# Two more places for a weight stream, and half-row rings in the second norm of a decoder layer

**Profile.** One profiled execution on the slowest core, in us unless ns is written; L12 is line 12 of the kernel. 1 busy time (PEld: TensorE's weight loads), 2 busy tenths in 40 slices (PEclk: granted clock), 3 DMA queues, 4 the chain that ended last, 5 costly groups with the idle time before them and its releaser, 6 DMA issues.

```text
span 588.8 us, 6957 instructions; the slowest of 8 cores (580.6 to 588.8 us)
## 1 busy us (share of the span) xinstructions
PE 566.4 (96%) x2852; PEld 417.3 (71%) x2852; DVE 328.2 (56%) x529; ACT 179.3 (30%) x276; POOL 24.0 (4%) x32
## 2 busy tenths in 40 slices
PE   6899999999999999999999999999999998799995
PEld 4888888887888878888888888899696442333332
DVE  2798894797576685666576774775406511200001
ACT  4332631223123212323223251476117760110011
POOL 0100000000000000000000000433000000100001
PEclk9999999999999999999999999999999999888887
DMA  8999839575667669292754421351799999999990
GB/s 220 332 336 326 295 129 298 188 215 214 194 225 242 232 233 303 72 321 108 214 214 175 147 107 72 151 198 82 234 333 344 345 347 345 333 334 345 345 339 18
DMA packets 28433, 139.90 MB, mean 238 GB/s; under 512 B 4337, under 2 KB 4721, under 8 KB 18418
## 3 DMA queue, kind: packets, MB, share of 16 engines
q1 hardware_dynamic: 28112, 139.34, 69.8%
q10 hardware_dynamic: 290, 0.13, 0.1%
HBM read 139.19 MB, written 0.26 MB: 237 GB/s over the span
## 4 chain that ended last, share of the span: by engine, by line
PE 85%; DMA 5%; DVE 4%; ACT 3%; issue 1%; POOL 1%; POOLq 0%; ACTq 0%; DVEq 0%
PE bank L1200 30%; PE bank L1362 17%; PE bank L1219 16%; PE bank L1285 7%; PE bank L1327 4%; DMA f_raw_gu<-in_gu 3%; PE bank L1355 2%; PE bank L1237 2%; DMA identF<-in_ident 1%; PE bank L1251 1%; PE bank L1299 1%; PE bank L1467 1%; DVE minus_max L1095 1%; ACT f_hi_gu L358 1%; DVE h_own L1155 1%
## 5 line engine op out<-in xcount | busy, mean ns | idle before, releaser
L1200 PE MATMUL bank<-u_hi,f_hi_gu 128*128 128x512 f32 x288 | 112.0, 389 | 0.0
L1200 PE MATMUL bank<-u_hi,f_lo_gu 128*128 128x512 f32 x288 | 112.0, 389 | 0.0
L1200 PE MATMUL bank<-u_lo,f_hi_gu 128*128 128x512 f32 x288 | 112.0, 389 | 0.0
L1362 PE MATMUL bank<-stream_slot,u_own 128*64 128x512 f32 (+1 forms) x288 | 69.7, 639 | 1.0 <-DVE u_own L1174 1.0
L914 DVE SCALAR_TENSOR_TENSOR hT<-bank,gate,hT 128x512 f32<-128x512 f32 x80 | 57.3, 746 | 23.6 <-PE bank L1219 23.6
L1200 PEld LDWEIGHTS bank<-u_hi,f_hi_gu 128*128 128x128 f32 x288 | 54.1, 188 | 11.3
L1200 PEld LDWEIGHTS bank<-u_lo,f_hi_gu 128*128 128x128 f32 x288 | 54.1, 188 | 11.2
L1200 PEld LDWEIGHTS bank<-u_hi,f_lo_gu 128*128 128x128 f32 x288 | 54.1, 188 | 11.2
L1219 PE MATMUL bank<-f_hid_hi,f_hi_dn 128*128 128x512 f32 x144 | 56.5, 392 | 1.6 <-DVE hT L914 1.5
L1219 PE MATMUL bank<-f_hid_lo,f_hi_dn 128*128 128x512 f32 x144 | 56.1, 389 | 0.0
L1219 PE MATMUL bank<-f_hid_hi,f_lo_dn 128*128 128x512 f32 x144 | 56.0, 389 | 0.0
(11 more groups left out here) (237 smaller groups left out, 774.6 us busy)
## 6 DMA issues: line engine op xcount, KB each, us to landing
stream_slot<-in_stream SPq DMA_DIRECT2D x57, 1024.0 KB, 14.7
ada_ring<-in_w_ada SPq DMA_DIRECT2D x36, 512.0 KB, 11.6
ada_extra<-in_w_ada SPq DMA_DIRECT2D x36, 512.0 KB, 11.8
f_raw_gu<-in_gu SPq DMA_DIRECT2D x18, 1024.0 KB, 7.4
f_raw_dn<-in_dn SPq DMA_DIRECT2D x18, 512.0 KB, 6.1
f_raw_first<-in_gu_first SPq DMA_DIRECT2D x8, 512.0 KB, 16.7
hT<-in_xT SPq DMA_DIRECT2D x4, 512.0 KB, 8.2
k_w_raw<-in_wk SPq DMA_DIRECT2D x1, 1536.0 KB, 10.3
```

Source lines behind the costliest of these rows:

```text
L1200: mm = M(out, w, x, start=(kt == 0 and j == 0), stop=(kt == DT - 1 and j == 2))
L1362: mm = M(out[h * OWN:(h + 1) * OWN, 0:n], x, w[:, h * n:(h + 1) * n], start=first, stop=last, skip_group_check=True)
```

**Old kernel.**

- median of 3 runs: 591.03 us
- the profiled execution: its time, and the span of its slowest core (2): 590.62 us, 588.8 us
- spans of the 8 cores: 580.6 to 588.8 us
- core 5: span, mean granted TensorE clock: 587.8 us, 0.984
- core 2: span, mean granted TensorE clock: 588.8 us, 0.970
- core 2, busy share: TensorE, VectorE, ScalarE, GpSimd: 96%, 56%, 30%, 4%
- core 2: bytes moved, mean rate: 139.90 MB, 238 GB/s

**Task.**

```python
def rms_norm(x, g):
    xf = x.astype(jnp.float32)
    y = xf * lax.rsqrt(jnp.mean(xf * xf, axis=-1, keepdims=True) + RMS_EPS)
    return y.astype(x.dtype) * g

def modulate(h, g, shift, scale):
    return rms_norm(h, g) * (1.0 + scale[:, None, :]) + shift[:, None, :]

def swiglu(u, wg, wu, wd):
    return (jax.nn.silu(u @ wg) * (u @ wu)) @ wd

def hybrid_mixer(u, w_in, ...):
    proj = u @ w_in
    q_n, kv_c, kv_s, kv_w, g_n, q_s, kv_b, g_m = split_cols(proj, IN_SIZES)
    y_a = nsa_attention(q_n, kv_c, kv_s, kv_w, g_n, ...)   # compressed, selected, window keys
    y_b = swa_sink_attention(q_s, kv_b, sinks)
    gate_a, gate_b = g_m[..., :D_MODEL], g_m[..., D_MODEL:]
    merged = jax.nn.sigmoid(gate_a) * (y_a @ w_up_a) + jax.nn.sigmoid(gate_b) * (y_b @ w_up_b)
    return merged @ w_out

def reference(...):
    h = x
    for l in range(DEPTH):
        mod = jax.nn.silu(c) @ w_ada[l] + b_ada[l]
        sh1, sc1, gt1, sh2, sc2, gt2, sh3, sc3, gt3 = jnp.split(mod, 9, axis=-1)
        u = modulate(h, g_ffn1[l], sh1, sc1)
        h = h + FFN_RES * gt1[:, None, :] * swiglu(u, w1_gate[l], w1_up[l], w1_down[l])
        u = modulate(h, g_mix[l], sh2, sc2)
        h = h + gt2[:, None, :] * hybrid_mixer(u, ...)
        u = modulate(h, g_ffn2[l], sh3, sc3)
        h = h + FFN_RES * gt3[:, None, :] * swiglu(u, w2_gate[l], w2_up[l], w2_down[l])
    return rms_norm(h, g_final)
```

**Change tried.** Two places (14 and 15, at 206 and 214 KB) are added; the scratch that the program reserves for descriptors is set to 1,024 bytes with them. They take the first two blocks of the stream, and their loads are issued within group `GLAST - 1`, ahead of that group's own down-projection weights. The other places follow in the old order, and a block now goes into the place of the one 16 before it. The rings `xn` and `u32` of the second norm hold half rows (1 KB) and lie at 124 to 130 KB; their index runs on over both halves. Place 0 now waits only for what the load of the last group's down-projection weights waited for. Places 6 and 7 (106 to 122 KB) share nothing with the norm any more, and their loads wait for no more than those of places 4 and 5: the end of the last down projection. The two sets of semaphores of the own-token norms become one set with counts that run on; this changes no order.

```diff
 SLOT = 2048
-SLOTS = 14
+SLOTS = 16
+EARLY = [14, 15]
+DMA_SCRATCH = 1024
...
-PLACE, FREED_BY = list(range(8)) + [8, 9], [0] * 10
+PLACE, FREED_BY = EARLY + list(range(10)), [0] * (len(EARLY) + 10)
...
-    k.norm2 = norm_buffers(k, 2, sq=142, total=122, xn=(124, 126, 128), u32=(110, 112, 118), ss=(2, 6), bc=(3, 7))
+    k.norm2 = norm_buffers(k, 2, sq=142, total=122, xn=(124, 125, 126), u32=(127, 128, 129), ss=(2, 6), bc=(3, 7))
...
-              for j, kb in enumerate((74, 82, 90, 98, 58, 66, 106, 114, 150, 182, 158, 190, 166, 174))]
+              for j, kb in enumerate((74, 82, 90, 98, 58, 66, 106, 114, 150, 182, 158, 190, 166, 174, 206, 214))]
...
-    s.xn = [at(f"xn{n}_{j}", [P, T], F32, kb) for j, kb in enumerate(xn)]
-    s.u32 = [at(f"u32_{n}_{j}", [P, T], F32, kb) for j, kb in enumerate(u32)]
+    s.xn = [at(f"xn{n}_{j}", [P, HT], F32, kb) for j, kb in enumerate(xn)]
+    s.u32 = [at(f"u32_{n}_{j}", [P, HT], F32, kb) for j, kb in enumerate(u32)]
...
-def norm_xn(k, s, eng, builder, rms, t, half=None):
-    if t >= 3:
-        eng.wait_ge(s.s_u32, (half or 0) * DT + t - 2)
-    cols = tokens_of(half)
-    builder.tensor_tensor(s.xn[t % 3][:, cols], k.hT[:, t, cols], rms, ALU.mult).then_inc(s.s_xn, 1)
-
-
-def norm_low(k, s, eng, builder, t, half=None):
-    eng.wait_ge(s.s_u32, (half or 0) * DT + t + 1)
-    cols = tokens_of(half)
-    builder.tensor_tensor(k.ul[:, t, cols], s.u32[t % 3][:, cols], k.uh[:, t, cols].bitcast(F32), ALU.subtract)\
+def norm_xn(k, s, eng, builder, rms, t, half):
+    i, cols = half * DT + t, tokens_of(half)
+    if i >= 3:
+        eng.wait_ge(s.s_u32, i - 2)
+    builder.tensor_tensor(s.xn[i % 3][:, :], k.hT[:, t, cols], rms, ALU.mult).then_inc(s.s_xn, 1)
+
+
+def norm_low(k, s, eng, builder, t, half):
+    i, cols = half * DT + t, tokens_of(half)
+    eng.wait_ge(s.s_u32, i + 1)
+    builder.tensor_tensor(k.ul[:, t, cols], s.u32[i % 3][:, :], k.uh[:, t, cols].bitcast(F32), ALU.subtract)\
         .then_inc(s.s_ul, 1)
 
 
-def norm_scalar_modulate(k, s, act, A, B, t, half=None):
-    cols, h = tokens_of(half), half or 0
-    act.wait_ge(s.s_xn, h * DT + t + 1)
-    k.nc.scalar.activation(k.uh[:, t, cols], s.xn[t % 3][:, cols], ACT.Identity, bias=B[:, t:t + 1],
+def norm_scalar_modulate(k, s, act, A, B, t, half):
+    i, cols = half * DT + t, tokens_of(half)
+    act.wait_ge(s.s_xn, i + 1)
+    k.nc.scalar.activation(k.uh[:, t, cols], s.xn[i % 3][:, :], ACT.Identity, bias=B[:, t:t + 1],
                            scale=A[:, t:t + 1]).then_inc(s.s_uh, 1)
-    if t >= 3:
-        act.wait_ge(s.s_ul, h * DT + t - 2)
-    k.nc.scalar.activation(s.u32[t % 3][:, cols], s.xn[t % 3][:, cols], ACT.Identity, bias=B[:, t:t + 1],
+    if i >= 3:
+        act.wait_ge(s.s_ul, i - 2)
+    k.nc.scalar.activation(s.u32[i % 3][:, :], s.xn[i % 3][:, :], ACT.Identity, bias=B[:, t:t + 1],
                            scale=A[:, t:t + 1]).then_inc(s.s_u32, 1)
 
 
...
+                def load_place(i):
+                    j = PLACE[i]
+                    sp.dma_start(k.slot[j][:, :], a.stream[i]).then_inc(s_slot[j], 16)
...
+                    elif g == GLAST - 1:
+                        for i in range(len(EARLY)):
+                            load_place(i)
                     load_dn(g)
...
-                for i, name in enumerate(STREAM):
+                for i in range(len(EARLY), len(STREAM)):
                     j = PLACE[i]
                     if FREED_BY[i]:
                         sp.wait_ge(s_used, FREED_BY[i])
-                    elif j == 0:
+                    elif j == 1:
                         sp.wait_ge(s_up[1], GROUPS)
                     elif j == 2:
                         sp.wait_ge(s_dn_mm, DT * GLAST)
                     elif j == 4:
                         sp.wait_ge(s_dn_mm, DT * GROUPS + DT)
-                    elif j == 6:
-                        sp.wait_ge(n2.s_ul, 2 * DT)
-                        sp.wait_ge(s_uo, DT)
                     elif j == 8:
                         sp.wait_ge(s_k, 2)
                     elif j == 10:
@@ -582,7 +582,7 @@
                     elif j == 12:
                         sp.wait_ge(s_k, KTS)
                         sp.wait_ge(s_v, QT)
-                    sp.dma_start(k.slot[j][:, :], a.stream[i]).then_inc(s_slot[j], 16)
+                    load_place(i)
...
-                    G.tensor_copy(k.uo[:, t], n2.u32[t % 3][:, OWN0:T]).then_inc(s_uo, 1)
+                    G.tensor_copy(k.uo[:, t], n2.u32[(DT + t) % 3][:, OWN0 - HT:]).then_inc(s_uo, 1)
...
-    nc = bacc.Bacc("TRN2", target_bir_lowering=False, num_devices=CORES)
+    nc = bacc.Bacc("TRN2", target_bir_lowering=False, num_devices=CORES,
+                   dynamic_dma_scratch_size=DMA_SCRATCH)
```

**Effect.** The kernel now needs 1.3% less time.

The ratio of the times is 0.987 (95% interval 0.984 to 0.990): 590.88 us become 583.2 us (590.88 x 0.987). It rests on three of the six executions of the changed kernel (582.14, 583.34 and 584.16 us); in the other three (598.87, 599.87 and 636.64 us) one to three pairs of cores were at a low clock, and these are left out. None of the kernel before's four timed executions took over 591.76 us, so over all timed executions the median rose, from 590.88 to 599.37 us. The profiled execution of after is the one of 598.87 us, so its profile has to be read by core.

The account below looks back on a forecast made before the run. The final feed-forward stage was taken as bound by the weight stream on core 5 and low clock on core 2. Gaining 9.4 us gives about 582 us; likely low clocks raise it to 583.5 us, range 579 to 591.

Parts of the forecast that it names:

- the time without any low clock: Whole kernel: full-clock cores end near 579 to 580 us, plus 1.8 us above the slowest span, about 582 us.
- something for low clocks: Whole kernel: low clocks expected for part of the stage on some core, putting the likeliest case a little above the bound.
- Two bounds in the final stage: Final feed-forward stage: the weight stream bounds core 5 (576.55 us); the 0.81 clock bounds core 2 (579.39 us).
- Four blocks into idle time: Weight stream: two blocks into added places, two no longer waiting for the second norm, each worth 3.0 us.
- the stream 12 us ahead: Weight stream, after the early loads: runs up to 4 x 3.0 = 12 us ahead.
- 9.4 us on the path of core 5: Final feed-forward stage, core 5: projections finish at 569.1 us instead of 578.5, a gain of 9.4 us.
- TensorE's own limit: Final feed-forward stage, core 5: 27.3 us of full-clock work from 541.84 us, ending at 569.1 us.
- The half-row rings count for nothing in themselves: Second norm: same arithmetic in the same order while the matrix engine works through it, so nothing counted.
- A core at 0.81 gains nothing: Final feed-forward stage: a core held at 0.81 never waits for the stream, so gains nothing.
- it keeps the time at 590 to 591 us: Whole kernel: a core held at 0.81 keeps the time at 590 to 591 us.
- The strongest way to the other side: Final stage: low clock reaches more cores or begins earlier, 593 us; chance of slower by over 0.2% is 0.05.

Follow-up runs that it names:

- the rings alone: The whole change without the two added places (14 places, half-row rings, places 6 and 7 awaited sooner), against the kernel before: ratio 0.9985, full-clock cores 583.8 us.

**Why the prediction was right, and which step failed.**

**The measured outcome and its cause.** In executions in which all cores kept the full clock the change made the kernel 1.3% faster, 583.2 against 590.9 us, inside the forecast range of 579 to 591 us and next to the 583.5 us named. That it lies so near is in part luck: the forecast had put the time without any low clock at about 582 us and added something for low clocks, and the executions behind the 583.2 us had none; a loss on the path of the full-clock cores, told below, stood in for it. The cause of the gain: the weight stream is two blocks (2.1 MB, 6 us of DMA at about 345 GB/s) and a little more ahead when the final feed-forward block begins, so that TensorE hardly waits for it. On cores at full clock the matmuls' waits fell from 4.6 to 7.2 us to 0 to 0.8 us and the matmuls of the final block from 67.9 to 71.3 us to 61.9 to 63.2 us. With the added places alone the full-clock cores took 579.0 us where the kernel before took 584.7 and the whole change 577.6; so the two added places, loaded early, are the main cause. The same two places loaded late, once the key projections had ended, gave 581.8 us: the depth of the ring counts for some of it (2.0 us beyond the earlier places 6 and 7 alone), the early loads for more (4.2 us).

**Two bounds in the final stage: right.** The forecast was that full-clock cores are bound by the stream and cores at a granted clock of 0.81 by TensorE. Taking 4 MB out of the kernel before's stream took 4.9 us off the full-clock cores (584.7 to 579.8 us) and nothing off the others (590.4 us before, 590.8 with less to load).

**Four blocks into idle time, the stream 12 us ahead: wrong.** This is the step that failed: the forecast counted 3.0 us for each of four blocks that go out earlier. Four blocks did go out early: by 411 us core 5 had moved 14.0 MB instead of 9.6. But those of places 6 and 7 were mostly given back at once. The loads are issued in order, and next in line are places 8 and 9, which wait until the keys are projected (about 418 us). In the kernel before, the queue waited 19.9 us for the norm's own rows and then only 3.0 us for the keys; without the first wait it stood 21.4 us at the second, and from 411 to 421 us the DMA moved 18 GB/s instead of 152. Places 6 and 7 freed early, without the two added places, took 0.9 us off the full-clock cores, which is not clear of the noise, and on top of them 1.4 us (579.0 to 577.6 us). On core 5 the lead at 506 us was 2.9 MB or 8.5 us (at 341 GB/s), not 12. I had counted the idle time that the blocks moved into, and not the idle time that they would leave behind.

**9.4 us on the path of core 5: the right bound, high by 1.6 us.** The forecast took the smaller of the stream's 12 us and TensorE's own limit, 569.1 us. Core 5 ended its projections at 570.7 us instead of 578.5, 7.8 us sooner. From its fourth chunk on it went at the forecast pace (from 543.09 to 570.7 us is 27.6 us, forecast 27.3). The other 1.3 us were lost ahead of it: its first chunk took 13.52 us where 12.57 were read before, in a stretch where the granted clock was low (0.76 in 506 to 520 us, before 0.81), and it began 0.3 us later. Because TensorE's limit is reached with a lead of about 8 us, the error in the stream's lead hardly showed in the time. With 4 MB less in the changed kernel's stream the full-clock cores stay at 577.5 us, where they had 577.6.

**The half-row rings count for nothing in themselves: right.** From the last down projection to the first scores core 5 took 68.8 us in both.

**A core at 0.81 gains nothing: right; that it keeps the time at 590 to 591 us: wrong in the first comparison.** On a core at 0.81 a chunk took 12.76 us in both kernels, and no matmul waited for the stream. But the two executions of the changed kernel with one low pair took 598.87 and 599.87 us, where the profiled execution of the kernel before, with a low pair too, took 590.62. In the profiled one of them the low clock came at about 459 us and not at 513, which the forecast had not allowed for. On the chip of the later runs two to three of the four pairs were low in a mean execution, of either kernel; the whole change measured a ratio of 1.000 (0.996 to 1.0045) there, with medians of 596.33 us against 595.97 before. The forecast value 583.5 us thus holds for executions in which all cores keep the full clock, and where a pair does not, the kernel gained nothing.

**The strongest way to the other side, more low clock once no core rests: not borne out where it could be counted.** On the chip of the later runs there were 2.9 low pairs per execution against 2.7, and low-clock cores spanned 591.1 us against 590.9, so the change did not bring the low clock forward there. In the first comparison three of six executions of the changed kernel had low pairs, which is too few beside four of the kernel before to tell a difference from chance; what decides when and where the low clock comes is not settled by these runs.

**What to carry to other kernels.**

When a prefetch wait is removed, look at the next wait in the same in-order queue before counting the gain: what is freed early counts only up to the moment at which the queue would have moved on anyway. A place that did not exist before has no wait of its own, and the loads into two such places in a stretch with idle DMA kept their whole lead here. Where two bounds on different cores are 1 us apart (587.8 us of stream on core 5, 588.8 us of low clock on core 2), removing one shows only in the executions in which the other is absent; compare spans of cores at the same clock, not the kernel's time alone.

**What the runs showed of the hardware.**

- **A third clock value, by pairs of cores.** Cores 0/1, 2/3, 4/5 and 6/7 change together. In the profiled executions a low pair is at 0.81 from some 459 to 518 us on to the end of its projections, apart from short stretches at 0.50 behind pauses of TensorE, and takes 12.76 us for a chunk of 10.45 us; within one die one pair can be low and the other not (with the rings alone, cores 4 and 5 had 0.989 and 0.988, cores 6 and 7 had 0.965 and 0.968). The Trainium skill, "TensorE: Matmul & The Clock Gate", section "Seeing it yourself", names a peak-current limiter that holds a die at 13/16 of 2.4 GHz. The value agrees with the 0.81 of these rows; that it takes a whole die does not, since here it took pairs.
- **Some executions ran at 0.81 nearly throughout on some cores.** Three of the 55 executions of the kernel before beside the experiments took 612.5 to 661.0 us, and two of the 12 of the whole change 661.9 and 665.4 us; the slowest cores had a mean clock of 0.81 to 0.82 in all of these but the one of 612.5 us (0.92), so these cores were low nearly all the time. None of these executions was profiled.
- **A wait costs clock as well.** On core 5 of the kernel before, matmuls waited 1.98 us for the stream up to 565.74 us; from 566 to 569 us the granted clock was 0.50 (1.2 GHz), and 16 matmuls took 3.49 us where the next 16 of the same shape took 1.95. Here it cost nothing, since the stream's last block set the end.
- **The low clock is far more frequent in some runs than in others.** 0 to 1 pair per execution in most of the first comparison, 2.1 to 2.9 on the chip of the experiments, with no kernel standing out.
- **The rate of the stream.** 341 and 344 GB/s on core 5 from 442 to 506 us, after and before, with all cores loading. The Trainium skill, "HBM Reference", section "Specifications (TRN2)", gives about 358 GB/s as a core's share with both cores of a domain streaming; the rows lie 4 to 5% below it. Once the other core of a pair has its last block, the rate is higher: in the kernel before the stream of core 1 ends at 568 us, and core 0 moves 401 to 451 GB/s from then to 573 us.
